# Two-layer hybrid encoder trunk on Trainium2: x held back beside V's weights, boundary banks and loads placed anew, attention's background behind the weighted sums

**Profile.** The page is one execution under the profiler, slowest core; times in us unless marked ns, Lnnn a source line. Parts: engine busy times, 40 slices in busy tenths (PEclk is TensorE's granted clock), DMA queues, the critical chain, the costliest instruction groups (busy, mean ns, idle before and its releaser), DMA issues.

```text
span 1480.3 us, 25677 instructions; the slowest of 8 cores (1468.4 to 1480.3 us)
## 1 busy us (share of the span) xinstructions
PE 1372.2 (93%) x8580; PEld 694.6 (47%) x8736; DVE 717.6 (48%) x1089; ACT 654.4 (44%) x919; POOL 484.7 (33%) x554
## 2 busy tenths in 40 slices
PE   2999888899999999999989889888999999999997
PEld 1545555544444444444444555554444444444443
DVE  2616765684832225433471465667776322252225
ACT  3647676745332222333442576665543322222222
POOL 2301101134553335434550101111464433453335
PEclk9999999999999999999999999999999999999999
DMA  9511101104125343544341111102033243455442
GB/s 258 102 15 16 29 3 30 30 22 58 33 37 100 71 63 60 96 87 71 58 65 15 16 16 30 30 4 48 1 58 65 39 91 65 75 163 93 91 64 115
DMA packets 43423, 88.06 MB, mean 59 GB/s; under 512 B 2464, under 2 KB 33696, under 8 KB 39200
## 3 DMA queue, kind: packets, MB, share of 16 engines
q0 software_dynamic: 36816, 65.62, 27.1%
q1 hardware_dynamic: 6336, 20.25, 3.9%
q10 hardware_dynamic: 144, 0.52, 0.2%
HBM read 143.62 MB, written 8.39 MB: 103 GB/s over the span
## 4 chain that ended last, share of the span: by engine, by line
PE 76%; DVE 7%; issue 6%; POOL 4%; DMA 3%; ACT 2%; DVEq 0%; POOLq 0%; ACTq 0%
PE PS L480 21%; PE PS L250 17%; PE PS L498 10%; PE PS L257 7%; PE PS L322 7%; PE PS L376 6%; PE PS L356 3%; DMA RING<-w_in_p 2%; PE PS L516 2%; ACT PTB L587 2%; DMA RING<-w_c 2%; DVE OT L946 2%; POOL X L1004 1%; POOL ST L992 1%; POOL ST L989 1%
## 5 line engine op out<-in xcount | busy, mean ns | idle before, releaser
L480 PE MATMUL PS<-HT,RING 128*128 128x512 bf16 x1505 | 341.0, 380 | 7.0 <-DMA RING<-w_c 5.4
L587 ACT ACTIVATE PTB<-PS 128x1024 bf16<-128x1024 f32 (+1 forms) x320 | 267.5, 894 | 112.9 <-PE PS L356 71.7
L928 DVE TENSOR_TENSOR M<-PS,GT 128x512 f32<-128x512 f32 x192 | 132.5, 691 | 330.9 <-PE PS L498 233.4
L250 PE MATMUL PS<-HT,RING 128*128 128x512 bf16 x1251 | 282.7, 380 | 5.8 <-DVE YA L776 4.2
L659 ACT ACTIVATE GT<-PS,VPP 128x512 bf16<-128x512 f32 x192 | 131.4, 687 | 325.2 <-PE PS L480 325.1
L480 PEld LDWEIGHTS PS<-HT,RING 128*128 128x128 bf16 x1536 | 150.1, 98 | 185.3 <-issue 7.3
L250 PEld LDWEIGHTS PS<-HT,RING 128*128 128x128 bf16 x1280 | 124.0, 98 | 149.2 <-issue 6.8
L1075 POOL TENSOR_TENSOR M<-M 128x512 f32<-128x512 f32 x64 | 80.8, 1262 | 250.0 <-DVE M L928 250.0
L376 PE MATMUL PS<-VA,PTB 128*128 128x130 bf16 x2176 | 151.4, 222 | 0.3 <-DVE OS L783 0.3
L376 PEld LDWEIGHTS PS<-VA,PTB 128*128 128x128 bf16 x2176 | 135.5, 99 | 31.0 <-issue 4.4
L322 PE MATMUL PS<-HT,RING 128*128 128x512 bf16 x456 | 119.6, 382 | 16.2 <-DVE YA L776 9.3
(11 more groups left out here) (100 smaller groups left out, 1507.3 us busy)
## 6 DMA issues: line engine op xcount, KB each, us to landing
RING<-w_c POOLq DMA_DIRECT2D x32, 1152.0 KB, 9.4
RING<-w_in_p POOLq DMA_DIRECT2D x14, 1024.0 KB, 9.7
X<-x SPq DMA_DIRECT2D x16, 512.0 KB, 14.1
RING<-w_out_p POOLq DMA_DIRECT2D x8, 1024.0 KB, 9.1
y<-X SPq DMA_DIRECT2D x16, 512.0 KB, 2.8
RING<-w_in_p POOLq DMA_DIRECT2D x8, 512.0 KB, 5.8
POSTG<-post_g_rep SPq DMA_DIRECT2D x2, 512.0 KB, 8.0
PREG<-pre_g_rep ACTq DMA_DIRECT2D x1, 512.0 KB, 6.2
```

The lines of the kernel that those rows point to most:

```text
L250: ins = pe.matmul(out=PS[:, b, :], lhsT=W[:, k, col0:col0 + 128], rhs=HT[:, k, tb * 512:(tb + 1) * 512], start=(k == 0), stop=(k == 7))
L480: ins = pe.matmul(out=PS[:, b, :], lhsT=W[:, (n * 8 + k) * 128:(n * 8 + k + 1) * 128], rhs=HT[:, k, tb * 512:(tb + 1) * 512], start=(k == ...
L587: drain(act.activation(out=M.PTB[:, g % 4, :, c0:512], in_=PS[:, b - 1:b + 1, c0:512], func=AF.Exp, scale=0.125), b)
L928: drain(dve.tensor_tensor(out=(M.M0, M.M1, M.M1)[n][:], in0=PS[:, b, :], in1=M.GT[:, n, :], op=ALU.mult), b)
```

**Starting point.**

| what | before |
|---|---|
| runs, median of 3 | 1480.56 us |
| the profiled execution | 1481.32 us |
| its span, slowest core (4) | 1480.3 us |
| spans of the 8 cores | 1468.4 to 1480.3 us |
| busy: TensorE matmul, VectorE, ScalarE, GpSimd | 1372.2, 717.6, 654.4, 484.7 us |
| matmuls, weight loads | 8580, 8736 |
| granted TensorE clock, mean of core 4 | 0.991 |

**Computes.**

```python
h = rms_norm(x, pre_g)
z = h @ w_in                      # 1024 x 4608: q,k,v,g_a | p_in,g_b | s_u,s_v,g_c
y_a = rms_norm(diff_attention(q, k, v, lam), subln_g) * (1 - lam_init)   # 4 heads, chunk-causal
y_b = multi_scale_pool(p_in, pool_w, pool_b, pool_scale)                 # windows 2, 4, 8, 16
y_c = spatial_gating(s_u, s_v, ...)                                      # gelu(u) * (W LN(gelu(v)) + b)
ys = stack([y_a, y_b, y_c]) * silu(stack([g_a, g_b, g_c]))
merged = sum_n(sigmoid(h @ w_merge + b_merge)_n * (ys_n @ w_branch_n))
x = x + rms_norm(merged @ w_out, post_g)
```

**Patch.** It reorders and renames; the arithmetic stays. The background units of all even items go behind the pair's weighted sums, on TensorE and VectorE alike (LATE holds every even item, and no odd item has one). te_out(3, 3) goes ahead of the first pooling unit on VectorE. In layer 1 V takes 7 banks and all transposes bank 1. Each block of w_in_p becomes one run in each partition. x[7] and the tiles behind it wait for V's weights. The two loads at the end of each half go between out_rstd and x_rstd of tile 7. ScalarE does a small Exp at the head of both layers' attention, not of layer 0 alone. The last tile of the output is stored as two halves, the lower from ScalarE's queue.

```diff
+LATE = set(range(0, len(ITEMS), 2))
...
-    M.w_in_d = din("w_in_p", [L, 128, 8, 4608])
+    M.w_in_d = din("w_in_p", [L, 128, 8 * 4608])
...
-            proj_tm(held["V"], t, ("V", l, t), t % 6)
+            proj_tm(held["V"], t, ("V", l, t), t % 6 if l == 0 else (0, 2, 3, 4, 5, 6, 7)[t % 7])
...
                 if 1 <= t <= 8:
-                    tr(l, t + 7, 6 + t % 2)
+                    tr(l, t + 7, 1)
...
+        def background(g):
             for kind, h, n, k0 in BACKGROUND[g]:
                 if kind == "QK":
                     qk_unit(h, n, 7, k0, k0 + 4)
                 else:
                     te_unit(h, n)
+        for g in range(len(ITEMS)):
+            if g % 2 == 0 and g + 2 < len(ITEMS):
+                scores(g + 2)
+                scores(g + 3)
+            if g not in LATE:
+                background(g)
             weighted(g)
+            if g - 1 in LATE:
+                background(g - 1)
...
-        if l == 0:
-            act.wait_ge(S.lam, 4)
-            act.activation(out=M.ST[:, 4:8], in_=M.ST[:, 0:4], func=AF.Exp).then_inc(S.lam_exp, 1)
+        act.wait_ge(S.lam, 4 if l == 0 else 7)
+        act.activation(out=M.ST[:, 4:8], in_=M.ST[:, 0:4], func=AF.Exp).then_inc(S.lam_exp, 1)
...
+    act.wait_ge(S.xp, 16 * L)
+    act.dma_start(out=M.y_d[T - 128:T, 0:512], in_=M.X[:, NT - 1, 0:512]).then_inc(S.out, 16)
...
         for g in range(len(COMBINE)):
+            if g < len(ITEMS) and g not in LATE:
+                background_out(g)
             if g < len(ITEMS) and ITEMS[g][3] > 0:
                 h, qb, kt, r = ITEMS[g]
                 o_out(4 * h + qb, r + 3)
+            if g - 1 in LATE:
+                background_out(g - 1)
             for n, part in COMBINE[g]:
                 combine(n, part)
...
         step(dve.memset(M.WB[:, 0:16], 0.0))
+        te_out(3, 3)
         dve.wait_ge(S.rcnt, 16)
...
             ins.then_inc(S.pl, 1)
-            if ui == 0:
-                te_out(3, 3)
...
-            out = slot[:, 0:8 * n].rearrange("p (k n) -> p k n", k=8)
-            src = M.w_in_d[l, :, :, c0:c0 + n]
+            out = slot[:, 0:8 * n]
+            src = M.w_in_d[l, :, 8 * c0:8 * (c0 + n)]
...
                 out_rstd(l, t)
+                if tl == 7:
+                    load()
+                    load()
                 if hf == 1 and l + 1 < L and tl >= 2:
                     x_rstd(l + 1, t - 2)
             add_lower(l, hf * 8 + 7)
-            load()
             if hf == 1 and l + 1 < L:
                 x_rstd(l + 1, 14)
                 x_rstd(l + 1, 15)
-            load()
...
             sp.wait_ge(S.x[2], 16)
+        elif t == 7:
+            sp.wait_ge(S.ring[0], 16)
...
-        sp.wait_ge(S.xp, 16 * (L - 1) + t + 1)
+        if t < NT - 1:
+            sp.wait_ge(S.xp, 16 * (L - 1) + t + 1)
         sp.wait_ge(S.xd, 16 * (L - 1) + t + 1)
-        sp.dma_start(out=M.y_d[t * 128:(t + 1) * 128, :], in_=M.X[:, t, :]).then_inc(S.out, 16)
-    sp.wait_ge(S.out, 16 * NT)
+        if t < NT - 1:
+            sp.dma_start(out=M.y_d[t * 128:(t + 1) * 128, :], in_=M.X[:, t, :]).then_inc(S.out, 16)
+        else:
+            sp.dma_start(out=M.y_d[t * 128:(t + 1) * 128, 512:1024], in_=M.X[:, t, 512:1024]).then_inc(S.out, 16)
+    sp.wait_ge(S.out, 16 * (NT + 1))
```

More of the change, by code:

```diff
@@ L388, in pe_program @@
         scores(1)
-        for g in range(len(ITEMS)):
-            if g % 2 == 0 and g + 2 < len(ITEMS):
-                scores(g + 2)
-                scores(g + 3)
+        def background(g):
             for kind, h, n, k0 in BACKGROUND[g]:
@@ L818, in dve_program, with background_out @@
         dve.wait_ge(S.lam, 7)
-        for g in range(len(COMBINE)):
-            for kind, h, n, k0 in BACKGROUND[g] if g < len(ITEMS) else ():
+        def background_out(g):
+            for kind, h, n, k0 in BACKGROUND[g]:
                 if kind == "TE":
@@ L824, in dve_program @@
                     qk_out(h, n)
+        for g in range(len(COMBINE)):
+            if g < len(ITEMS) and g not in LATE:
+                background_out(g)
             if g < len(ITEMS) and ITEMS[g][3] > 0:
@@ L1149, in _prep_weights @@
     cols = np.array(cols)
-    w_in_p = np.ascontiguousarray(w_in[:, :, cols].reshape(L, 8, 128, 4608).transpose(0, 2, 1, 3))
+    w_in_k = w_in[:, :, cols].reshape(L, 8, 128, 4608).transpose(0, 2, 1, 3)
+    w_in_p = np.concatenate([w_in_k[:, :, :, c0:c0 + n].reshape(L, 128, 8 * n) for c0, n in
+                             sorted(WIN_OFF.values())], axis=2)
     w_merge = np.asarray(inp["w_merge"], f)
```

**Effect.** The kernel now needs 1.2% less time.

| what | before | after |
|---|---|---|
| runs | 1480.13, 1480.56, 1480.92, 1481.42 us | 1461.71, 1462.14, 1463.53 us |
| the profiled execution | 1481.32 us | 1462.14 us |
| its span, slowest core | 1480.3 us (core 4) | 1461.0 us (core 0) |
| spans of the 8 cores | 1468.4 to 1480.3 us | 1455.8 to 1461.0 us |
| busy: TensorE matmul, VectorE, ScalarE, GpSimd | 1372.2, 717.6, 654.4, 484.7 us | 1374.7, 720.0, 654.1, 482.5 us |

The median of after is 1462.14 us, the ratio 0.9876, 95% interval 0.9857 to 0.9896. The profiled execution of after is 19.2 us shorter than that of before, where the sum in the prediction had 20.5. TensorE's busy time rose by 2.5 us, so its idle time fell by 21.8, from 108.1 to 86.3.

The account below looks back on a forecast made before the run. TensorE's work plus its waits was taken as the bound; -4.5 -9 -2.4 -1.3 -4.8 +1.8 -0.3 = -20.5 took the profiled 1481.3 to 1460.8, the median forecast being 1460.0 us, range 1448 to 1471.

Parts of the forecast that it names:

- part (a): Attention, transposes at items 2 and 3 with a projection behind: waits for bank 7 shrink, -0.9 each, -5.4 in six.
- part (b): Attention, the 0.47 wait at 173.03, three a layer: it vanishes, -0.6 each, -3.6 in six.
- Start, -4.5: Start: V's weights in larger pieces land at 15 to 16 us; -4.5 us, bounds 0 and -10.2.
- Attention, -9: Both layers' attention: background units behind weighted sums cut waits for bank 7; sum -11.4, taken as -9, bounds +3 and -20.
- Part (c): Attention, the 1.75 wait at 273.59, once a layer: ONB ready earlier, about -1.2 each, -2.4 in two.
- rival "gains nothing": Attention: VectorE's chain is the same work reordered, the wait only moves along; 1469 us, chance 0.16.
- slower rival: Attention: bank 7's drain 0.7 later for each of 43 drained units a layer costs 60 us; 1529 us, chance 0.04.
- te_out(3, 3), -2.4: Pooling: TensorE's 2.12 wait goes, a new 0.9 wait comes; -1.2 a layer, -2.4 us, bounds 0 and -4.2.
- Exp, -1.3: Head of layer 1's attention: the small Exp hides the table load, TensorE's wait 2.36 becoming 1.08; -1.3 us.
- Merge loads, -4.8: Merge: loads issued 2.3 earlier; the 1.97 wait goes, layer 1's 3.47 becomes 1.2; -4.8 us, bounds -2 and -7.
- Boundary, +1.8: Layer boundary: 7 idle us replace 5.2, low clock hits V's fourth tile; +1.8 us, bounds -2 and +4.
- End, -0.3: Last store of 512 KB, 2.8 us from issue to landing, split into two halves; -0.3 us, bounds 0 and -1.4.

Follow-up runs that it names:

- e4: The changed kernel without the wait ahead of x[7], new layout of w_in_p kept; 1463.66 us.
- e5: The changed kernel with w_in_p in the old layout (8 runs of 2 KB a partition), the wait ahead of x[7] kept; 1466.68 us.
- e3: The changed kernel with LATE empty, attention's background units ahead of the pair's weighted sums again; 1470.14 us, ratio to before 0.9929.
- e2: The changed kernel with te_out(3, 3) back behind the first pooling unit, on VectorE alone; 1463.26 us.
- e8: The changed kernel with te_unit(3, 3) behind the second pooling unit's PIN and GB on TensorE, te_out(3, 3) behind the first unit on VectorE; 1462.02 us.
- e11: The changed kernel with the small Exp in layer 0 only and the last tile stored whole from SyncE's queue; 1467.48 us.
- e7: The changed kernel with the two loads at the end of each half back behind add_lower and x_rstd of the last tiles; 1466.92 us.
- e1: The changed kernel with layer 1's V in banks 0 to 5 and transposes in banks 6 and 7 again; 1460.43 us, ratio to before 0.9863.
- e6: The changed kernel with both start parts undone, old layout of w_in_p and no wait ahead of x[7]; 1471.99 us.

**Why the prediction was right, and where it was not.**

The sum was close (-20.5 against -19.2) because errors of both signs met in it, and that they nearly cancelled is luck. Of the mechanisms, those of the start, of part (a) of attention, of the Exp, of the merge loads and of the boundary held; part (b) of attention and the gain of te_out(3, 3) did not.

*Start, -4.5.* The mechanism held (one for one, 8 pieces an engine), its size did not. The weights landed at 19.0, not at 15 to 16: from 8 to 12 us part of the 130 packets were still small, and 62 pieces in 4 us make 8.3 us for 128, not 7.1. x was held back more, its third tile 19.87, not 17.4, and it, not the weights, set the first V tile. The term was too small because core 2, at -4.0, was taken as the bound of the gain: the stage got 5.5 shorter in the mean, core 2's copy came 5.0 earlier, and between the slowest cores it was 6.8. The wait before x[7] was costed at nothing and, beside the new layout, is worth nothing (e4); e5 shows it would have done two thirds of the work alone.

*Attention, -9.* Part (a) was right in mechanism: 1.19 + 1.07 became 1.32, and between two like scores 8.08 us became 7.49, -0.6 in place of -0.9. Part (b), -0.6 each, failed: the drain got cover but the cast did not come sooner, so 0.20 ahead of the transposes and 0.47 behind became 0.41 and 0.33, and the scores around it stand 7.46 apart where they stood 7.48. Part (c) gave -0.75, not -1.2. By those, -3.6 + 0 - 1.5 = -5.1; the stages give -2.7 in layer 0 and as much in layer 1, -5.4. The prediction took -9. What brought the whole near it is the clock, which it counted only in a rival: layer 1's attention is 6.3 shorter, and beyond the 2.7 and the table load's 1.3 another 2.3 is no wait; core 4 of before has two low-clock stretches there and none in layer 0. e3 bears the split out, with 2.5 in layer 0. So VectorE's chain, as the rival "gains nothing" had it, was the limit in part (b), and took about a third of the forecast gain in (a) and (c). The slower rival, 0.7 for each drained unit, did not occur: the transposes' waits grew by 1.1 in all.

*te_out(3, 3), -2.4.* Failed. The step left out is the second pooling unit: VectorE came to the first unit 1.4 later, counted from ONB, but to the second still 0.8 later, and the wait of 0.71 ahead of its product took back most of what 2.12 to 1.03 had given. By e2 the part is worth +0.2 without the clock; core 4's -1.4 is the low-clock stretch of before, which the prediction said it did not count. e8's placement gives -0.4 against the change.

*Exp, -1.3.* The wait went from 2.36 to 1.08, as worked out. With the clock it was 2.4 to 3.4 (e11).

*Merge loads, -4.8.* -1.6 and -2.5 make -4.1; e7 gives 4.3. Layer 1's wait is 2.09 where 1.2 was forecast; it fell by 1.4, and the other 1.1 of that stage is the low clock behind it, which the prediction had seen.

*Boundary, +1.8.* +2.3 on core 0. The chain came as worked out, one wait of 7.27 released by ScalarE; the low clock then lasted longer than before. e1 shows that the banks are its cause. e7 and e5 show that with them the load issues enter: 0.7 for having them there at all, and 2 more where they are long.

*End, -0.3.* -0.5 on the cores that end last (37.5 to 37.0; e11 gives it back). The two halves were issued 0.56 apart and took 2.1 and 2.2 from issue to landing, where a whole tile took 2.8:

```profile
1458.23 0.35 ACTq L690 DMA_DIRECT2D y<-X  x1
1458.79 0.33 SPq L1160 DMA_DIRECT2D y<-X  x1
```

So the last piece is half as large, and the other half is on its way before it. The Trainium skill, "DMA: Bandwidth & Descriptors", Rules for kernel authors, says that spreading DMAs over queues brings no bandwidth and only saves issue time; the gain here is no proof against it, as half of the bytes also started earlier.

What stays open: which wait lets the clock fall on a core and not on its neighbour. It fell behind waits of 1.19 and 1.07 close together (before, at 163), behind one of 2.36 and behind 1.08 and 0.39, and in each case not every time but for e11. The parts undone one by one (e3 8.0, e6 9.9, e7 4.8, e11 4.2, less e1's 1.7) also sum to 25 us, while the change as a whole gave 19: each figure has the clock and 2 or 3 us between chips in it, and e6's has the 2 at the boundary that exist only beside the new banks.

**What to carry to other kernels.**

Where two loads run side by side, look at the size of their pieces. Here their queues had equal numbers of packets (247 and 247 before, 62 and 61 after), so the weights got 0.25 MB against x's 0.91 in pieces of 1 KB, and 0.51 against 0.24 in pieces of 8 KB. One contiguous run a partition also shortened the issue on GpSimd. Or hold back what isn't needed yet: the wait before x[7] alone gave two thirds of the same gain. When a drain is moved on an in-order engine, follow it until the chain is idle: of te_out's 1.4, 0.8 came back one unit later. And where a wait of TensorE goes, look whether a stretch at the low clock goes with it: in e11 it was worth 1.1 to 2.1 beside 1.3 of wait, and it can't be counted on, since it fell on some cores and not on others.

**What was not expected of the hardware.**

The length of a load's issue on GpSimd depends on the layout of the source: 1.84 for two blocks of w_in_p in 8 runs a partition, 1.17 in one run. One for one held between packets of 8 KB and 4 KB (62 and 61 in 4 us); by the Trainium skill, "DMA: Bandwidth & Descriptors", Queues, rings and completion order, an engine goes round its queues packet by packet, and the trace agrees. With a wait of 2.36 ahead of layer 1's third scores TensorE went to 1.2 GHz on 8 cores of 8 in e11 and 4 of 8 in before; with 1.08 it did so on none of the change, 4 of e5 and 3 of e6.
